# One core's slice of a sparse-attention and pooling trunk: inputs stored in the order in which the transfers read them

## The chip, the cores and the metric

The kernel runs on all 8 cores of one Trainium2 chip. Each core computes 128 of the 1024 tokens and needs no word from another core during the run; it gets its own rolled copy of x and a copy of all weights in device memory (HBM). The metric is the device time in microseconds of the slowest core. Cores 0 to 3 lie on one die, 4 to 7 on the other.

## The reference, cut to what matters

One layer and a last norm, all in float32, with S = D = 1024:

```python
h = rmsnorm(x, norm1_g)
proj = h @ w_in                       # q, three pairs of k and v, gates, pool input, merge gates
k_cmp, v_cmp = compress_kv(k_c, ...), compress_kv(v_c, ...)
a = nsa_attention(q, k_cmp, v_cmp, k_s, v_s, k_w, v_w, nsa_gates) @ w_attn_proj
b = pool_mixer(u_pool, w_pool, pool_scale) @ w_pool_proj
x = x + (merge[..., 0, :] * a + merge[..., 1, :] * b) @ w_out
h = rmsnorm(x, norm2_g)
x = x + square(relu(h @ w_ff1)) @ w_ff2          # D_FF = 4096
out = rmsnorm(x, final_g)
```

A core needs keys and values of all earlier tokens, so each core reads the whole of x (transposed, features on partitions), projects keys and values for all 1024 tokens, and does the rest for its own 128 tokens only.

## The kernel before

**How a product is made.** TensorE works on float32r operands. To keep float32 accuracy, each operand is split into a high part (a copy rounded to float32r) and a low part (what is left), and a product is three matmuls: high by high, high by low, low by high (helper `three`, L1260 to L1262; the same by hand for the first keys, L1303). ScalarE (ACT) makes the high parts (L590 for weights, L602 for x), VectorE (DVE) the low parts (L404 for weights, L851 for x). So each piece of x or of a weight goes from HBM by DMA to a raw tile, then through ACT, then through DVE, and then to TensorE (PE).

**The pieces.** x is a tile of 128 partitions by 8 k tiles by 1024 tokens. It is loaded in 9 pieces (`PIECES`, `load_x`, L488 to L490): the first k tile as two halves of 512 tokens, then seven whole k tiles. A weight panel is 128 partitions by 4 quarters; a quarter (two k tiles of 512 columns) is one transfer of 512 KB, 4 KB on each partition. The two key panels PKA and PKB have narrower quarters (256 KB), and their first quarter comes in two halves of 128 KB, numbered 0 and 4 (`HALF_OF_0`). The value panel PV has quarters of 280 KB. There are 29 panels in all; the 26 wide ones (104 quarters) lie in `w_panels`, and `panel_src` (L133) names the source of each quarter.

**How the sources lie before.** `x_t` is [128, 8, 1024] in HBM, so a transfer of one k tile reads 128 rows of 4 KB (2 KB for a half) that lie 32 KB apart. `w_panels` is [26, 128, 4, 1024]: a quarter reads 128 rows of 4 KB, 16 KB apart. `w_k` is [2, 128, 4, 512]: rows of 2 KB (1 KB for a half), 8 KB apart. `w_v` is [128, 4, 560]: rows of 2240 bytes, 8960 bytes apart. `mask`, `w1`, `w_pool`, `ident`, `x_own` and `gain_out` are each read whole, as one block of HBM.

**What orders the work.** Each engine runs its instructions in the order in which the program lists them, and nothing is reordered. Nearly all transfers are issued by SyncE (SP) on one queue. Only the column constants, the first half quarter of PKB and the second of PKA are issued by ACT on a second queue (L630, L633). SP issues the first half quarter of PKA, four pieces of x, a quarter of PKA, two pieces of x, and so on; then the rest of PKB, the value panel, the query panel PQ and tables, all without a wait for a tile. From there each quarter of a wide panel waits until its place in one of seven raw slots is free (`load_quarter`, L492 to L508): three merge panels (PM+1 to PM+3) wait for the last value product, the mixer panels (PAB, PAB+1) for the slot that they take over, and from the first feed-forward panel on each quarter waits for the products of the panel seven places before it.

**The start.** PE runs matmuls on ones (L1297) until the first pieces are there. ACT then takes, in this order: the first half quarter of PKA (L590), both halves of x piece 0 (L602), the half quarter of PKB, the two squares of x (L609), the other half of PKA's first quarter, then for each further k tile its high part and its square. DVE takes the low parts (L851) and sums the squares (L858). PE does the PKA products of a k tile as soon as both parts of it are there.

**The middle and the end.** After the keys come values, queries and compression, then the scores and softmax (L940, L951, L701), the turned probabilities (L1555, copied to high and low parts by L590 `pth` and L1026), and, between them, the merge gates from raw panels (L1528). ACT splits the mixer panel's first four quarters between those copies. Then mixer, output projection and eight blocks of feed-forward follow, each fed by panels through ACT and DVE.

Of the kernel before, what the change touches and what calls it, by code (L numbers as in the profile page):

```python
# [20 lines left out]
P = 128  # L21
S = 1024
D = 1024
KT = D // P
HALF = 512
# [16 lines left out]
VCOLS = 2 * P + NGATE  # L42
# [15 lines left out]
PKA, PKB, PV, PQ, PU, PM, PAB, PO, PF = 0, 1, 2, 3, 4, 5, 9, 11, 13  # L58
KCOLS = 2 * P
HALF_OF_0 = 4  # L60
FJ = FF // HALF
N_PAN = PF + 2 * FJ
# [25 lines left out]
def panel_cols(n):  # L88
    return {PKA: 2 * KCOLS, PKB: 2 * KCOLS, PV: 2 * VCOLS}.get(n, 2 * HALF)


def part_of(n, j):

    if n <= PKB and j in (0, HALF_OF_0):
        return 0, slice(j // 4 * KCOLS, (j // 4 + 1) * KCOLS)
    return j, slice(0, panel_cols(n))
# [14 lines left out]
def build_program(nc):  # L111

    def dram_in(name, shape):
        return nc.dram_tensor(name, shape, F32, kind="ExternalInput").ap()

    x_t = dram_in("x_t", [P, KT, S])
    x_own = dram_in("x_own", [P, D])
    mask_in = dram_in("mask", [P, S + P + CP])
    cols_in = dram_in("cols", [P, C_COLS])
# [5 lines left out]
    w1_in = dram_in("w1", [P, 2, PAIRS, 2, HD])  # L125
    w2_in = dram_in("w2", [HD, 3 * HD])
    w_pool_in = dram_in("w_pool", [P, 4, P])
    w_v_in = dram_in("w_v", [P, 4, 2 * VCOLS])
    w_k_in = dram_in("w_k", [2, P, 4, 2 * KCOLS])
    w_pan_in = dram_in("w_panels", [N_PAN - PQ, P, 4, 2 * HALF])  # L130
    out = nc.dram_tensor("out", [P, D], F32, kind="ExternalOutput").ap()

    def panel_src(n, j):  # L133
        return w_k_in[n, :, part_of(n, j)[0], part_of(n, j)[1]] if n <= PKB else w_v_in[:, j, :] if n == PV else w_pan_in[n - PQ, :, j, :]

    ctx = ExitStack()
    with ctx:
# [27 lines left out]
        x_raw = at("x_raw", [P, KT, S], U[0])  # L165
# [139 lines left out]
        x_ld = [sem(f"x_ld{i}") for i in range(KT + 1)]  # L305
# [176 lines left out]
        @block.sync  # L482
        def _(sp):
            def load_early(n, j):
                q, w = part_of(n, j)
                sp.dma_start(raw_of(n)[:, q, w], panel_src(n, j)).then_inc(early_ld[n][j], 16)

            def load_x(i):  # L488
                k, tokens = PIECES[i]
                sp.dma_start(x_raw[:, k, tokens], x_t[:, k, tokens]).then_inc(x_ld[i], 16)  # L490

            def load_quarter(n, j):  # L492
                if n == PU:

                    sp.wait_ge(chid_mm, 2)
                    sp.wait_ge(kw_mm, 4)
                elif n == PM:
                    wait_quarter_free(sp, PQ, j)
                elif PM < n < PAB:
                    sp.wait_ge(v_mm, TT - FAR)  # L500
                elif n >= PAB:
                    if n <= PF:
                        wait_quarter_free(sp, n - 5, j)
                    elif n <= PF + 2:
                        sp.wait_ge(pv_mm, GROUPS * NB)
                    else:
                        wait_quarter_free(sp, n - 7, j)
                sp.dma_start(raw_of(n)[:, j], panel_src(n, j)).then_inc(raw_ld[raw_slot(n)][j], 16)  # L508

            load_early(PKA, 0)  # L510
            load_x(0)
            load_x(1)
            load_x(2)
            for j in range(1, 4):
                load_x(2 * j + 1)
                load_early(PKA, j)
                load_x(2 * j + 2)
            for j in (HALF_OF_0, 1, 2, 3):
                load_early(PKB, j)
            sp.dma_start(ident[:], ident_in).then_inc(tables_ld, 16)  # L520
            sp.dma_start(pe_sb[:], pe_in).then_inc(tables_ld, 16)
            for j in range(4):
                load_early(PV, j)
            for j in range(4):
                load_quarter(PQ, j)
            sp.dma_start(w2[:], w2_in).then_inc(w2_ld, 16)
            sp.dma_start(w_pool[:], w_pool_in).then_inc(w2_ld, 16)
            sp.dma_start(mask[:], mask_in).then_inc(mask_ld, 16)
            sp.dma_start(halo_ok[:], halo_ok_in).then_inc(halo_ld, 16)
            sp.wait_ge(ka_mm, 4)  # L530
            sp.dma_start(w1[:], w1_in).then_inc(w1_ld, 16)
            for j in range(4):
                load_quarter(PM, j)

            sp.wait_ge(k_lo_done, 8)
            sp.dma_start(inv_count[:], inv_count_in).then_inc(count_ld, 16)
            for j in range(4):
                load_quarter(PU, j)
            for n, j in ORDER[ORDER.index((PM + 1, 0)):ORDER.index((PF, 0))] + \
                    [(n, j) for n in range(PF, N_PAN) for j in range(4)]:  # L540
                if (n, j) == (PF, 0):

                    sp.wait_ge(slc_top, HEADS)
                    sp.wait_ge(win_top, 2 * HEADS)
                    sp.dma_start(xo[:], x_own).then_inc(xo_ld, 16)
                load_quarter(n, j)
                if (n, j) == (PF + 3, 3):
                    sp.wait_ge(turned, GROUPS * NB)
                    sp.dma_start(gain_out[:].rearrange("p h n -> p (h n)"), gain_out_in).then_inc(gain_ld, 16)
            for h in range(2):  # L550
                sp.wait_ge(y_done[h], 1)
                cut = Y_CUTS[h]
                sp.dma_start(out[:, cut], y_out[:, cut]).then_inc(out_st, 16)
            sp.wait_ge(out_st, 32)
# [1181 lines left out]

def panels_by_rows(w):

    return w.reshape(-1, P, w.shape[1]).transpose(1, 0, 2).reshape(P, 4, -1)


def lay_out(x, norm1_g, w_in, cmp_pe, cmp_w1, cmp_w2, w_attn_proj, w_pool, pool_scale, w_pool_proj, w_out, norm2_g,
            w_ff1, w_ff2, final_g):

    w = w_in[0]
    kv = HEADS * HD
    gate = kv + 6 * P
    pool = gate + NGATE
    merge = pool + 4 * P

    kc, vc, ks, vs, kw, vw = (w[:, kv + P * i:kv + P * (i + 1)] for i in range(6))
    w_k = np.stack([panels_by_rows(np.concatenate(two, axis=1)) for two in ((kc, vc), (ks, kw))])
    panels = [panels_by_rows(w[:, 0:kv]), panels_by_rows(w[:, pool:merge])]
    panels += [panels_by_rows(w[:, merge + HALF * m:merge + HALF * (m + 1)]) for m in range(4)]
    mixers = np.concatenate([w_pool_proj[0], w_attn_proj[0]], axis=0)
    panels += [panels_by_rows(mixers[:, HALF * h:HALF * (h + 1)]) for h in range(2)]
    panels += [panels_by_rows(w_out[0][:, HALF * h:HALF * (h + 1)]) for h in range(2)]
    for kind, j in FF_ORDER:
        cut = slice(HALF * j, HALF * (j + 1))
        panels.append(panels_by_rows(w_ff1[0][:, cut] if kind == "up" else w_ff2[0][cut]))  # L1760

    w1 = cmp_w1[0].reshape(2, 2, PAIRS, P, HD).transpose(3, 0, 2, 1, 4)
    w2 = np.concatenate([cmp_w2[0, 0], cmp_w2[0, 0], cmp_w2[0, 1]], axis=1)

    pe = np.concatenate([cmp_pe[0], np.roll(cmp_pe[0], -1, axis=1)], axis=2).transpose(2, 0, 1)[:, :, ::2]
    pe = np.stack([pe.reshape(P, 2, 2, PAIRS).transpose(0, 1, 3, 2)] * GROUPS, axis=3)
    shared = {
        "ident": np.eye(P, dtype=np.float32),
        "gain_out": np.ascontiguousarray(np.broadcast_to(final_g, (P, D))),
        "pe": np.ascontiguousarray(pe),  # L1770
        "w1": np.ascontiguousarray(w1),
        "w2": np.ascontiguousarray(w2),
        "w_pool": np.ascontiguousarray(w_pool[0].transpose(1, 0, 2)),
        "w_v": np.ascontiguousarray(panels_by_rows(np.concatenate([vs, vw, w[:, gate:pool]], axis=1))),
        "w_k": np.ascontiguousarray(w_k),
        "w_panels": np.ascontiguousarray(np.stack(panels)),
    }
    maps = []
    for core in range(CORES):
        mask, inv_count, halo_ok, has_block = core_constants(core)  # L1780
        rolled = np.roll(x[0], S - (core + 1) * P, axis=0)
        x_t = np.ascontiguousarray(rolled.T.reshape(KT, P, S).transpose(1, 0, 2))
        cols = np.concatenate([norm1_g[0].reshape(KT, P).T, norm2_g[0].reshape(KT, P).T, pool_scale[0].reshape(4, P).T,
                               np.full((P, 1), EPS, np.float32), has_block[:, None]], axis=1)
        maps.append({**shared, "x_t": x_t,
                     "x_own": np.ascontiguousarray(rolled[S - P:]), "mask": mask, "inv_count": inv_count,
                     "halo_ok": halo_ok, "cols": np.ascontiguousarray(cols)})
    return maps
# [10 lines left out]
```

## Time and profile before

| what | us |
|---|---|
| median of 2 runs (lowest, highest) | 289.88 (289.32, 290.45) |
| the profiled execution, its time | 289.58 |
| its span (slowest core, first to last instruction) | 287.8 |
| spans of the 8 cores | 283.7 to 287.8 |
| PE busy, share of the span | 274.3, 95% |
| DVE busy, ACT busy | 239.5, 189.5 |
| DMA moved | 66.18 MB, mean 230 GB/s |

The time exceeds the span by 1.8 us in the profiled execution. PE busy counts the matmuls on ones at the start as well. Of the 66 MB, 54.5 MB are the 104 quarters of the wide panels and 4.2 MB are x.

### The profile page before, as it was taken

The page shows a single profiled execution, that of the slowest core. Times are in us where ns is not written, and L with a number is a line of the kernel's source. Part 1 is how long each engine was busy: PE and PEld are TensorE (multiplying, and loading weights), DVE is VectorE, ACT ScalarE, POOL GpSimd, SP SyncE. Part 2 cuts the span into 40 slices and gives each one's busy share as a digit, 9 for nine tenths or more (in the row PEclk, how much of TensorE's full clock was granted, in tenths as well). Part 3 has the DMA queues.
Part 4 walks back from the last instruction along what each step waited for, and adds up shares of the span by engine and source line. Part 5 has one row for each costly group of instructions (what it writes and reads, how often), then busy time and mean ns, then how long its engine had stood idle before and what let it go on. Part 6 is the DMA issues. An engine that isn't in the chain of part 4 may idle for free.

```text
span 287.8 us, 3925 instructions; the slowest of 8 cores (283.7 to 287.8 us)
## 1 busy us (share of the span) xinstructions
PE 274.3 (95%) x1381; PEld 219.7 (76%) x1381; DVE 239.5 (83%) x375; ACT 189.5 (66%) x303; POOL 8.7 (3%) x17
## 2 busy tenths in 40 slices
PE   7799999999999999898999999999999999999992
PEld 7477889889999866575567777876888888888782
DVE  0289969997678895998978769999998988989884
ACT  2689852655637456967575676776885965957633
POOL 0000000000000090000000000000000000000000
PEclk9999999999999999999999999999999999999999
DMA  6999950188207999930797199999999999993001
GB/s 126 272 366 329 320 212 3 19 248 271 84 0 189 350 262 342 336 130 1 237 323 245 28 321 285 315 301 359 340 325 323 334 329 344 362 347 144 2 0 74
DMA packets 20115, 66.18 MB, mean 230 GB/s; under 512 B 2624, under 2 KB 3456, under 8 KB 19968
## 3 DMA queue, kind: packets, MB, share of 16 engines
q1 hardware_dynamic: 19664, 65.66, 69.8%
q10 hardware_dynamic: 432, 0.27, 0.6%
q8 instruction: 11, 0.18, 0.3%
q14 instruction: 8, 0.07, 0.1%
HBM read 65.40 MB, written 0.52 MB: 229 GB/s over the span
## 4 chain that ended last, share of the span: by engine, by line
PE 61%; DVE 15%; DMA 11%; ACT 5%; issue 4%; SPq 3%; ACTq 0%; DVEq 0%
PE ps L1260 15%; PE ps L1261 15%; PE ps L1262 15%; DMA w_raw<-w_panels 7%; PE ps L1528 5%; DMA x_raw<-x_t 4%; DVE cmp_in L893 3%; SPq L508 3%; PE ps L1555 2%; DVE sq_acc L858 2%; DVE w_lo L404 2%; PE ps L1567 2%; PE ps L1399 1%; ACT w_hi L590 1%; DVE x_lo L851 1%
## 5 line engine op out<-in xcount | busy, mean ns | idle before, releaser
L404 DVE TENSOR_TENSOR w_lo<-w_raw,w_hi 128x1024 fp32r<-128x1024 f32 x92 | 107.9, 1221 | 3.3 <-ACT w_hi L590 3.2
L590 ACT ACTIVATE w_hi<-w_raw 128x1024 fp32r<-128x1024 f32 x92 | 90.9, 1053 | 4.7 <-PE ps L1262 2.8
L1260 PE MATMUL ps<-w_hi,hTh 128*128 128x512 f32 (+1 forms) x68 | 26.2, 386 | 0.3 <-DVE hTl L1207 0.3
L1260 PE MATMUL ps<-w_hi,x1Th 128*128 128x512 f32 x64 | 26.2, 410 | 0.0
L1261 PE MATMUL ps<-w_lo,hTh 128*128 128x512 f32 (+1 forms) x68 | 26.1, 384 | 0.0
L1262 PE MATMUL ps<-w_hi,hTl 128*128 128x512 f32 (+1 forms) x68 | 25.8, 379 | 0.0
L701 ACT ACTIVATE prob<-prob,shift 128x1024 f32<-128x1024 f32 (+2 forms) x24 | 18.4, 769 | 11.0 <-DVE shift L966 6.6
L1262 PE MATMUL ps<-w_hi,x1Tl 128*128 128x512 f32 x64 | 25.3, 396 | 0.0
L1261 PE MATMUL ps<-w_lo,x1Th 128*128 128x512 f32 x64 | 25.2, 394 | 0.0
L1026 DVE TENSOR_TENSOR ptl<-ps,pth 128x512 fp32r<-128x512 f32 x26 | 17.5, 687 | 6.8 <-ACT pth L590 6.8
L590 ACT ACTIVATE pth<-ps 128x512 fp32r<-128x512 f32 (+1 forms) x28 | 16.5, 595 | 9.8 <-PE ps L1555 9.6
L1528 PE MATMUL ps<-w_raw,own_f 128*128 128x512 f32 x48 | 22.2, 594 | 0.2 <-DVE top L940 0.2
L1555 PEld LDWEIGHTS ps<-ident_sb,prob 128*128 128x128 f32 (+1 forms) x112 | 13.6, 138 | 6.8 <-issue 3.2
L851 DVE SCALAR_TENSOR_TENSOR x_lo<-x_raw,cols_sb,x_hi 128x1024 fp32r<-128x1024 f32 (+1 forms) x9 | 10.4, 1163 | 8.9 <-ACT sq L609 8.9
L1555 PE MATMUL ps<-ident_sb,prob 128*128 128x128 f32 (+1 forms) x112 | 16.5, 273 | 0.4 <-DVE prob L986 0.4
L590 ACT ACTIVATE hTh<-ps 128x512 fp32r<-128x512 f32 x8 | 4.8, 599 | 17.4 <-PE ps L1669 17.4
L1260 PEld LDWEIGHTS ps<-w_hi,hTh 128*128 128x128 f32 x68 | 12.8, 188 | 3.8 <-DVE hTl L1207 0.8
L1528 PEld LDWEIGHTS ps<-w_raw,own_f 128*128 128x128 f32 x48 | 8.8, 189 | 8.1 <-issue 6.9
L1262 PEld LDWEIGHTS ps<-w_hi,hTl 128*128 128x128 f32 x68 | 12.8, 188 | 2.7
L1261 PEld LDWEIGHTS ps<-w_lo,hTh 128*128 128x128 f32 x68 | 12.8, 188 | 2.5
L1260 PEld LDWEIGHTS ps<-w_hi,x1Th 128*128 128x128 f32 x64 | 12.0, 188 | 3.1 <-DVE w_lo L404 0.6
L1262 PEld LDWEIGHTS ps<-w_hi,x1Tl 128*128 128x128 f32 x64 | 12.1, 188 | 2.9
(221 smaller groups left out, 595.3 us busy)
## 6 DMA issues: line engine op xcount, KB each, us to landing
w_raw<-w_panels SPq DMA_DIRECT2D x104, 512.0 KB, 18.2
x_raw<-x_t SPq DMA_DIRECT2D x7, 512.0 KB, 10.4
w_v_raw<-w_v SPq DMA_DIRECT2D x4, 280.0 KB, 11.5
w<-w SPq DMA_DIRECT2D x1, 1024.0 KB, 7.4
w_ka_raw<-w_k SPq DMA_DIRECT2D x3, 256.0 KB, 10.8
w_kb_raw<-w_k SPq DMA_DIRECT2D x3, 256.0 KB, 12.0
mask_sb<-mask SPq DMA_DIRECT2D x1, 608.0 KB, 13.5
x_raw<-x_t SPq DMA_DIRECT2D x2, 256.0 KB, 7.0
```

The costliest lines, as they stand in the source:

```text
L404: eng.tensor_tensor(lo_of(n)[:, q, w], raw_of(n)[:, q, w], hi_of(n)[:, hi_at(n, q), w].bitcast(F32), ALU.subtract).then_inc(lo_done, 1)
L508: sp.dma_start(raw_of(n)[:, j], panel_src(n, j)).then_inc(raw_ld[raw_slot(n)][j], 16)
L590: return nc.scalar.activation(dst, src, ACT.Copy)
L701: return nc.scalar.activation(row, row, ACT.Exp, scale=slope(h), bias=shift[:, h, branch:branch + 1], accum_out=esum[:, h, branch:branch + 1])
L851: dve.scalar_tensor_tensor(x_lo[:, k, tokens], x_raw[:, k, tokens], cols[:, C_G1 + k:C_G1 + k + 1], x_hi[:, k, tokens].bitcast(F32), ALU.m ...
L893: dve.tensor_tensor(cmp_in[ROWS[s], b, :, g, 0:CP], src[:, :, :, s].rearrange("d c l -> d l c"), row[:, :, :, s].rearrange("d c l -> d l c ...
L1026: dve.tensor_tensor(to, turn_bank(B)[0:n], pth[0:n, B % TURN_BUFS].bitcast(F32), ALU.subtract).then_inc(pt_lo, 1)
L1260: nc.tensor.matmul(dst, a_hi, b_hi, start=first, stop=False, skip_group_check=True)
L1261: nc.tensor.matmul(dst, a_hi, b_lo, start=False, stop=False, skip_group_check=True)
L1262: return nc.tensor.matmul(dst, a_lo, b_hi, start=False, stop=last, skip_group_check=True)
L1528: last = nc.tensor.matmul(merge_bank(m), own_f[:, k], pan(raw_of(PM + m), PM + m, j, s), start=k == 0, stop=k == KT - 1, skip_group_check= ...
L1555: last = nc.tensor.transpose(turn_bank(B)[0:n, r * P:(r + 1) * P], prob[:, r, col:col + n], ident[:])
```

## The change

The host stores x, the key panels, the value panel and the wide panels in another order, so that the bytes of each single transfer lie in one block of HBM: `x_t` becomes `x_0` (two blocks of 256 KB) and `x_rest` (seven of 512 KB), `w_k` becomes `w_k_0` (blocks of 128 KB) and `w_k_rest` (256 KB), `w_v` and `w_panels` get the quarter ahead of the partition. In a block, partition p's row follows that of partition p - 1. What lands in SBUF, which transfers there are, their sizes, their order and queues, all waits and all other instructions stay as they are.

```diff
-    x_t = dram_in("x_t", [P, KT, S])
+    x_0 = dram_in("x_0", [2, P, HALF])
+    x_rest = dram_in("x_rest", [KT - 1, P, S])
...
-    w_v_in = dram_in("w_v", [P, 4, 2 * VCOLS])
-    w_k_in = dram_in("w_k", [2, P, 4, 2 * KCOLS])
-    w_pan_in = dram_in("w_panels", [N_PAN - PQ, P, 4, 2 * HALF])
+    w_v_in = dram_in("w_v", [4, P, 2 * VCOLS])
+    w_k_0 = dram_in("w_k_0", [2, 2, P, KCOLS])
+    w_k_rest = dram_in("w_k_rest", [2, 3, P, 2 * KCOLS])
+    w_pan_in = dram_in("w_panels", [N_PAN - PQ, 4, P, 2 * HALF])
...
     def panel_src(n, j):
-        return w_k_in[n, :, part_of(n, j)[0], part_of(n, j)[1]] if n <= PKB else w_v_in[:, j, :] if n == PV else w_pan_in[n - PQ, :, j, :]
+        if n <= PKB:
+            return w_k_0[n, j // 4] if j in (0, HALF_OF_0) else w_k_rest[n, j - 1]
+        return w_v_in[j] if n == PV else w_pan_in[n - PQ, j]
...
-                sp.dma_start(x_raw[:, k, tokens], x_t[:, k, tokens]).then_inc(x_ld[i], 16)
+                sp.dma_start(x_raw[:, k, tokens], x_0[i] if i < 2 else x_rest[k - 1]).then_inc(x_ld[i], 16)
...
 def panels_by_rows(w):
-    return w.reshape(-1, P, w.shape[1]).transpose(1, 0, 2).reshape(P, 4, -1)
+    return w.reshape(4, -1, P, w.shape[1]).transpose(0, 2, 1, 3).reshape(4, P, -1)
...
-        "w_k": np.ascontiguousarray(w_k),
+        "w_k_0": np.ascontiguousarray(w_k[:, 0].reshape(2, P, 2, KCOLS).transpose(0, 2, 1, 3)),
+        "w_k_rest": np.ascontiguousarray(w_k[:, 1:]),
...
-        x_t = np.ascontiguousarray(rolled.T.reshape(KT, P, S).transpose(1, 0, 2))
+        x_t = rolled.T.reshape(KT, P, S)
...
-        maps.append({**shared, "x_t": x_t,
+        maps.append({**shared, "x_0": np.ascontiguousarray(x_t[0].reshape(P, 2, HALF).transpose(1, 0, 2)),
+                     "x_rest": np.ascontiguousarray(x_t[1:]),
```

## Rows read from the trace of the kernel before

**Rows 1.** The page: busy times, DMA slices and the chain that ended last.
```profile
PE 274.3 (95%) x1381; PEld 219.7 (76%) x1381; DVE 239.5 (83%) x375; ACT 189.5 (66%) x303; POOL 8.7 (3%) x17
...
GB/s 126 272 366 329 320 212 3 19 248 271 84 0 189 350 262 342 336 130 1 237 323 245 28 321 285 315 301 359 340 325 323 334 329 344 362 347 144 2 0 74
...
PE 61%; DVE 15%; DMA 11%; ACT 5%; issue 4%; SPq 3%; ACTq 0%; DVEq 0%
```
**Rows 2.** Spans of two cores, and core 7's chain of waits: the two longest DMA pieces.
```profile
core 6: 283.7 us, clock 0.997
core 7: 287.8 us, clock 0.999
...
2.11 10.44 DMA x_raw<-x_t
...
93.52 20.32 DMA w_raw<-w_panels
```
**Rows 3.** Core 7, DVE and ACT at the start (start, us, what, idle before).
```profile
7.33 0.72 ACT L602 ACTIVATE x_hi<-x_raw,cols_sb 128x512 fp32r<-128x512 f32 x1 [3.39 <-DMA x_raw<-x_t]
9.56 0.72 ACT L602 ACTIVATE x_hi<-x_raw,cols_sb 128x512 fp32r<-128x512 f32 x1 [1.51 <-DMA x_raw<-x_t]
12.57 1.15 ACT L602 ACTIVATE x_hi<-x_raw,cols_sb 128x1024 fp32r<-128x1024 f32 x1 [0.64 <-DMA x_raw<-x_t]
14.78 1.28 DVE L851 SCALAR_TENSOR_TENSOR x_lo<-x_raw,cols_sb,x_hi 128x1024 fp32r<-128x1024 f32 x1 [1.44 <-ACT sq L609]
```
**Rows 4.** Core 6, the same instructions.
```profile
5.88 0.72 ACT L602 ACTIVATE x_hi<-x_raw,cols_sb 128x512 fp32r<-128x512 f32 x1 [1.47 <-DMA x_raw<-x_t]
7.83 0.72 ACT L602 ACTIVATE x_hi<-x_raw,cols_sb 128x512 fp32r<-128x512 f32 x1 [1.23 <-DMA x_raw<-x_t]
12.30 1.28 DVE L851 SCALAR_TENSOR_TENSOR x_lo<-x_raw,cols_sb,x_hi 128x1024 fp32r<-128x1024 f32 x1 [0.69 <-ACT sq L609]
```
**Rows 5.** Core 7 by stretches: length, busy by engine, clock, DMA share and GB/s.
```profile
2.40:8.00 5.60, 4.74 (x34) 4.36 (x32) 0.43 (x1) 2.20 (x4) 0.00 (x0) 1.00 0.86 160
8.00:14.00 6.00, 4.30 (x16) 2.70 (x17) 2.08 (x4) 3.85 (x8) 0.00 (x0) 1.00 0.96 293
13.00:35.00 22.00, 21.55 (x93) 17.05 (x93) 19.97 (x22) 19.69 (x25) 0.89 (x1) 1.00 1.01 341
16.00:18.00 2.00, 1.72 (x8) 1.10 (x8) 1.80 (x3) 1.00 (x2) 0.00 (x0) 1.00 1.05 409
38.00:40.00 2.00, 2.00 (x10) 1.65 (x10) 1.93 (x6) 0.56 (x2) 0.00 (x0) 1.00 0.97 377
114.00:135.00 21.00, 19.15 (x95) 13.69 (x95) 18.73 (x39) 17.54 (x30) 0.00 (x0) 1.00 0.50 176
200.00:250.00 50.00, 49.68 (x222) 40.18 (x222) 46.42 (x48) 39.31 (x46) 0.00 (x0) 1.00 1.00 334
```
**Rows 6.** Core 6, one of the same stretches.
```profile
114.00:135.00 21.00, 20.18 (x94) 14.04 (x93) 20.05 (x48) 15.56 (x28) 0.00 (x0) 1.00 0.36 110
```
**Rows 7.** Core 7, ACT in the middle: the two waits for a panel.
```profile
113.86 1.06 ACT L590 ACTIVATE w_hi<-w_raw 128x1024 fp32r<-128x1024 f32 x1 [1.47 <-DMA w_raw<-w_panels]
120.25 1.06 ACT L590 ACTIVATE w_hi<-w_raw 128x1024 fp32r<-128x1024 f32 x1 [0.37 <-DMA w_raw<-w_panels]
```
**Rows 8.** Core 7, tile w_raw (ns, first and last start), all ACT waits on it, issue to landing.
```profile
L508 SPq DMA_DIRECT2D w_raw<-w_panels x104: 327/807/4991, 20.4 to 250.5; - x104
L590 ACT ACTIVATE w_hi<-w_raw x92: 1041/1052/1075, 42.1 to 275.2; 128x1024 fp32r<-128x1024 f32 x92
...
ACT w_hi L590 <- DMA w_raw<-w_panels: 1.8, 2, 1.5
...
DMA to landing us min/median/max: 3.9/18.2/22.8
```
**Rows 9.** The DMA view: two issues, KB each, median us to landing.
```profile
x_raw<-x_t SPq DMA_DIRECT2D x2, 256.0 KB, 7.0
...
w_ka_raw<-w_k SPq DMA_DIRECT2D x1, 128.0 KB, 2.7
```
**Rows 10.** Core 7, SP's first issue and its first of the feed-forward panels (start, us).
```profile
0.74 0.39 SPq L486 DMA_DIRECT2D w_ka_raw<-w_k  x1
...
163.21 0.80 SPq L508 DMA_DIRECT2D w_raw<-w_panels  x2
```

## The prediction

> **What bounds the kernel now.** The busy shares come first: PE works through 95% of the span, DVE through 83%, and the chain that ended last is 61% PE, 15% DVE and only 11% DMA [rows 1]. A change that touches transfers alone can give back no more than the places where a transfer is what the chain waits for. So the chain in order of time was read next, for its DMA pieces. Two are long [rows 2]: 10.44 us at 2.11, which is the third piece of x (the first whole k tile), and 20.32 us at 93.52, which is the first quarter of the first mixer panel. Everything else in the chain is PE, DVE or ACT.
>
> The first place is the start. On core 7, ACT takes the first piece of x at 7.33 after 3.39 us of idle time, the second after 1.51, the third at 12.57 after 0.64, and each of these waits ended with a landing of x [rows 3]. From the third piece on, DVE's low parts begin at 14.78, and from then on ACT, DVE and PE run nearly without a gap: 13 to 35 has PE at 21.55 of 22.00 [rows 5]. So the start of the third low part is a good clock for the front. Its meaning is seen from a second core. Core 6 starts it at 12.30 [rows 4], 2.48 us earlier, and its span is 283.7 against 287.8 [rows 2], 4.1 us shorter. Same program, same work: a landing that comes earlier is passed on to the end.
>
> The rest of the 4.1 us, 1.6, is at the second place. On core 7, ACT waits 1.47 us for a mixer quarter at 113.86 and 0.37 at 120.25 [rows 7], and as it also copies the turned probabilities, PE stands with it: 114 to 135 has PE at 19.15 of 21.00 on core 7 and at 20.18 on core 6 [rows 5, 6]. These two are all of ACT's waits for a wide panel in the run, 1.8 us [rows 8]. Afterwards panels are ahead: the last quarter is issued at 250.5 and lands, by the median of 18.2 us, at 268.7, while ACT takes it at 275.2 [rows 8].
>
> **The change, part by part.** It removes, adds and moves no instruction; it changes the addresses from which rows are read. Its whole effect is the time that a transfer takes. What tells that is GB/s over the DMA share in a row of the stretches view, the speed while the engines are busy [rows 5]. From 2.4 to 8 it is 160 / 0.86 = 186, from 8 to 14 it is 293 / 0.96 = 305, in the feed-forward stretch 334 / 1.00 = 334. From 38 to 40, where the transfers are the end of mask and w1, both blocks already, it is 377 / 0.97 = 389. Against this stands 16 to 18: x at 32 KB and w_ka at 8 KB pitch, 409 / 1.05 = 390. So rows far apart can run as fast as blocks do; only the first 6 us are slow by a factor of nearly two, with the 2 KB halves of x, 32 KB apart, and 1 KB rows of w_k. I take this slowness to lie, for its larger part, in those short rows at a wide pitch, because engines that are busy 86% of the time and move half as much wait inside their transfers and not for descriptors.
>
> *Front.* Up to the end of the third piece of x, 3 x 128 KB of w_k and 256 + 256 + 512 KB of x are read, 1.44 MB. The first transfer (128 KB) lands 2.7 us after its issue [rows 9]; of that about 2.3 us is latency, an estimate, 128 KB at 334 GB/s taking 0.4. So the landing is 0.74 (the first issue [rows 10]) + 2.3 + 1.44 MB over the rate. The measured 2.11 + 10.44 = 12.55 gives 152 GB/s, which agrees with the row's 160. Bounds for the new rate: 152, no gain at all, from the row of this stretch, and 389, from the blocks in 38 to 40. I take 293, that of the next stretch with the same kind of reads, since two queues still mix 1 KB and 2 KB rows here. Then the third piece lands at 0.74 + 2.3 + 4.9 = 7.9, and the first one, with about 640 KB read, at 5.3. From the first piece ACT needs, without its waits, 14.78 - 7.33 - 1.51 - 0.64 = 5.3 us until DVE can start the third low part (core 6: 12.30 - 5.88 - 1.23 = 5.2): 10.6. From the third piece it is 14.78 - 12.57 = 2.2: 10.1. The later counts, 10.6, so core 7 gains 14.78 - 10.6 = 4.2 us; after that ACT's own work is late, no longer x. The slowest of eight cores will not have the best rate, so I enter 3.6. Bounds of this term: 0 at 152 GB/s, and at 389 GB/s the first piece at 4.7 and the third low part at 10.0, 4.8 us. Below nothing: the rival on the slower side.
>
> *Later x, keys, values, PQ.* All land while ACT, DVE and PE are behind: from 13 to 35 DVE has 19.97 and PE 21.55 of 22 us [rows 5]. Cost or gain nothing; the cover is that work, and it is gone only if a k tile (512 + 128 KB in about 2.9 us of DVE work, 225 GB/s) came slower than that.
>
> *Middle.* The 1.84 us of waits [rows 7] end with transfers that stand in a queue for 20.32 us [rows 2], in which the engines move the quarters ahead of them. Were blocks as much faster as 389 against 334, these 20 us would be 2.8 shorter and the wait gone: 1.6 us, the share that core 6 does not have. Were they not faster, nothing. I take the half, 0.8.
>
> *Feed-forward.* PE has 49.68 of 50.00 [rows 5]. A faster panel only waits longer in its slot. Nothing.
>
> Sum: 3.6 + 0.8 = 4.4 us off the profiled execution's 289.58 (287.8 of span and 1.8 around it): 285.2. The median of the runs is 289.88, 0.3 above, within what two runs differ.
>
> DMA: Bandwidth & Descriptors of the Trainium skill, section Latency and other measured facts, has a rule against this change: rows 512 KiB apart still copied at 207 of 214 GB/s, and only pitches of 2 MiB and more lost much. By it 8 to 32 KB apart costs nothing, and the time would be the first rival's; the row of 16 to 18, at 390, agrees with the rule, that of 2.4 to 8 does not. HBM Reference of the Trainium skill, section Specifications, gives about 358 GB/s to each of two cores that stream at once; by that, as an estimate, the queue's 20 us could shrink by 1.3 at most, and the sum would be 284.7, which no row here confirms, as single stretches run at 390.
>
> **The rivals.** *The pitch doesn't matter.* The rows stay 1, 2 and 4 KB, the transfers stay as many, and the slow first 6 us belong to the beginning of a run: all cores start, two queues mix, tables load. For it: 390 at a 32 KB pitch, and core 6, with the same layout, has its third piece 2 us earlier, so something other than the layout also sets it. Against it: the very first transfer, w_ka with 1 KB rows, landed in 2.7 us, no sign of a slow beginning, while 256 KB of x took 7.0 [rows 9]. Price: nothing is gained, 289.6 (288.8 to 290.4).
>
> *Both places go.* Blocks run at 389 throughout: the third low part at 10.0, and core 6's tail without the middle wait, 283.7 - 12.30 = 271.4, gives a span of 281.4 and a time of 283.2; with the 0.45 us that PE still idles from 13 to 35 [rows 5] gone as well, 282.7. For it: mask and w1. Against it: those ran when little else was queued.
>
> *Blocks are slower.* All 16 engines then read inside one block of 512 KB at once instead of over 2 MB, and if memory serves neighbouring addresses from fewer places, panels slow down. Price at 10% less (334 to 300): the middle queue's 20 us become 22, +2 on ACT's wait; in feed-forward, from the first issue at 163.21 [rows 10] to 268.7, 105 us of transfers become 10.5 longer, of which 275.2 - 268.7 = 6.5 are cover, +4.0; sum 289.6 + 6.2 = 295.8. It decides from 6.5 / 105 = 6% on, that is below 314 GB/s; the middle pays from the first percent. Against it: 389 for blocks.
>
> **How the numbers follow.** Forecast 285.2, with 283.0 to 287.5 for its own unknowns (the rate at the front from 220 to 389, the middle from 0 to 1.6): 45%. The pitch doesn't matter: 30%. Both places go: 13%. Blocks are slower: 7%. The last 5% are gains between the first two, 287.5 to 288.8. A measurement of this kernel can tell about 2%, 5.8 us, so faster means below 284.1: all of the third case and a third of the forecast's, 0.28. Slower means above 295.7: 0.06, most of the last rival. Within: 0.66. The range for 8 in 10 reaches from 282.5, below which only part of the third case lies, to 290.4, which takes in the first rival and leaves out the last.
>
> **What would show it.** Right: from 2.4 to 8 the speed (GB/s over share) rises from 186 to near 300; ACT's waits for x before its third piece shrink from 5.5 us in sum to under 3; DVE's third low part starts near 10.6 on core 7 and on all cores within a microsecond of it; the cores' spans draw together near 283.4; from 200 to 250 nothing changes for PE. The middle step is right if the wait at 113.86 is about halved. Wrong: a first x piece that still lands after 7, with the speed there below 220, is the first rival; a feed-forward stretch below 314 GB/s with ACT waiting for panels is the last.

## The result, and the profile after

| | before | after |
|---|---|---|
| median of the runs side by side, us | 289.19 | 286.81 |
| profiled execution: time, longest span, us | 289.58, 287.8 | 285.76, 284.0 |
| spans of the 8 cores, us | 283.7 to 287.8 | 283.2 to 284.0 |

The ratio of after to before is 0.9911, 95% interval 0.9881 to 0.9942: 0.9% faster, the same by the bound of 2%. A second measurement, in another job, gave 0.9863 (0.9814 to 0.9911). All spans and ratios below leave out cores whose granted clock was lowered for a whole run (below 0.98); two kernels had so few undisturbed runs that they stand without a ratio.

The page of after answers to [rows 1] and, in its last line, to the ACT row of [rows 8]. Lines after L490 have moved by 4 (L590 is L594, L851 is L855).

```profile
PE 273.9 (96%) x1381; PEld 220.7 (78%) x1381; DVE 239.5 (84%) x375; ACT 189.4 (67%) x303; POOL 9.1 (3%) x17
...
GB/s 169 300 348 308 314 208 3 78 255 269 28 9 272 305 347 346 343 10 9 277 327 204 79 281 320 328 348 342 348 302 313 332 360 338 339 335 151 2 0 75
...
PE 68%; DVE 18%; ACT 6%; issue 4%; DMA 2%; SPq 0%; ACTq 0%; DVEq 0%
...
L594 ACT ACTIVATE w_hi<-w_raw 128x1024 fp32r<-128x1024 f32 x92 | 90.9, 1053 | 2.9 <-PE ps L1266 2.8
```

Transfers were 11% of the chain [rows 1] and are 2%. ACT's 92 high parts of wide panels waited 1.8 us for landings and wait for none now. The chain's only long transfer that is left is the second piece of x, on core 5 (start, us, what):

```profile
1.65 6.37 DMA x_raw<-x
```

Core 7 at the start, as [rows 3]:

```profile
6.25 0.72 ACT L606 ACTIVATE x_hi<-x_raw,cols_sb 128x512 fp32r<-128x512 f32 x1 [2.32 <-DMA x_raw<-x]
7.96 0.72 ACT L606 ACTIVATE x_hi<-x_raw,cols_sb 128x512 fp32r<-128x512 f32 x1 [0.98 <-DMA x_raw<-x]
10.24 1.14 ACT L606 ACTIVATE x_hi<-x_raw,cols_sb 128x1024 fp32r<-128x1024 f32 x1
12.43 1.28 DVE L855 SCALAR_TENSOR_TENSOR x_lo<-x_raw,cols_sb,x_hi 128x1024 fp32r<-128x1024 f32 x1 [0.69 <-ACT sq L613]
```

ACT waits 3.3 us for x (5.5 before) and no longer for the third piece; the third low part starts at 12.43 instead of 14.78. Over the eight cores it starts between 11.6 and 12.5 (12.3 to 14.8 before). Core 7 by stretches, as [rows 5], with 88 to 114 added, where before had 302 at a share of 0.97:

```profile
2.40:8.00 5.60, 5.60 (x35) 5.60 (x34) 0.42 (x1) 2.29 (x5) 0.00 (x0) 1.00 0.91 228
8.00:14.00 6.00, 5.55 (x25) 3.97 (x23) 3.66 (x6) 5.89 (x9) 0.00 (x0) 1.00 1.02 302
88.00:114.00 26.00, 25.41 (x136) 19.87 (x135) 22.40 (x52) 15.56 (x37) 7.25 (x10) 1.00 0.99 327
114.00:135.00 21.00, 20.18 (x94) 14.03 (x93) 20.04 (x48) 15.55 (x28) 0.00 (x0) 1.00 0.30 101
200.00:250.00 50.00, 50.00 (x225) 40.47 (x224) 46.45 (x47) 38.46 (x45) 0.00 (x0) 1.00 1.00 333
```

The speed (GB/s over share) from 2.4 to 8 is 228 / 0.91 = 251 (186 before); from 88 to 114 it is 330 (311); from 200 to 250 it is 333 (334). PE has 20.18 in the middle stretch, as core 6 had before [rows 6]. The first stretch falls into two halves that behave differently. Core 7 before, then after:

```profile
2.00:5.00 3.00, 3.00 (x21) 3.00 (x20) 0.43 (x1) 1.79 (x3) 0.00 (x0) 1.00 0.90 170
5.00:8.00 3.00, 2.14 (x17) 1.75 (x16) 0.00 (x0) 0.67 (x1) 0.00 (x0) 1.00 0.79 153
```
```profile
2.00:5.00 3.00, 3.00 (x17) 3.00 (x15) 0.42 (x1) 1.79 (x3) 0.00 (x0) 1.00 0.81 166
5.00:8.00 3.00, 3.00 (x22) 3.00 (x22) 0.00 (x0) 0.77 (x2) 0.00 (x0) 1.00 1.00 294
```

From 2 to 5, while the small first pieces of x and w_k are read, the change gave little on this core (189 and 205) and nothing in the mean of the eight (218 and 205). From 5 to 8 the speed rose from 194 to 294 here, from 225 to 299 in the mean. Last, the spans. First before, the six cores that [rows 2] leave out:

```profile
core 0: 287.4 us, clock 0.999
core 1: 284.0 us, clock 0.995
core 2: 284.0 us, clock 0.999
core 3: 287.4 us, clock 0.998
core 4: 284.9 us, clock 0.996
core 5: 285.3 us, clock 0.996
```

And after, all eight:

```profile
core 0: 283.8 us, clock 0.997
core 1: 283.4 us, clock 0.998
core 2: 283.2 us, clock 0.999
core 3: 283.9 us, clock 0.999
core 4: 283.9 us, clock 0.997
core 5: 284.0 us, clock 0.997
core 6: 283.6 us, clock 0.996
core 7: 283.8 us, clock 0.999
```

Read them as pairs: 0 and 1, 2 and 3, 4 and 5, 6 and 7. Before, three of the four pairs end 3.4 to 4.1 us apart, one core near 284 and its neighbour near 287.5; after, none by more than 0.7. Which core of a pair is late changes from run to run. In 48 runs of the kernel before, taken beside the experiments, the spans of two neighbours go against each other (correlations of -0.66 to -0.77), those of any other two cores do not go together (within 0.30 of zero), and 95% of the pairs end over 1 us apart. The time of the kernel is that of the slowest late core. The Trainium skill's HBM Reference, section Specifications (TRN2), has the two cores of a pair share one memory's bandwidth; that the spans of neighbours, and only theirs, go against each other fits it.

### The profile page after: what moved, and what is told of

Read it like the earlier page. It is cut to its first block, busy times and chain, and to the rows that moved or that the text cites. A ratio compares the mean times of both kernels' runs of the same rounds, so it can differ in the third digit from the quotient of the medians.

```text
span 284.0 us, 3925 instructions; the slowest of 8 cores (283.2 to 284.0 us)
## 1 busy us (share of the span) xinstructions
PE 273.9 (96%) x1381; PEld 220.7 (78%) x1381; DVE 239.5 (84%) x375; ACT 189.4 (67%) x303; POOL 9.1 (3%) x17
## 4 chain that ended last, share of the span: by engine, by line
PE 68%; DVE 18%; ACT 6%; issue 4%; DMA 2%; SPq 0%; ACTq 0%; DVEq 0%
PE ps L1264 16%; PE ps L1265 16%; PE ps L1266 15%; PE ps L1532 5%; PE ps L1559 3%; DVE cmp_in L897 3%; PE ps L1493 2%; DVE sq_acc L862 2%; DMA x_raw<-x 2%; DVE w_lo L408 2%; PE ps L1392 2%; DVE prob L990 2%; PE ps L1571 2%; ACT w_hi L594 2%; PE ps L1403 1%
## 5 line engine op out<-in xcount | busy, mean ns | idle before, releaser
L594 ACT ACTIVATE w_hi<-w_raw 128x1024 fp32r<-128x1024 f32 x92 | 90.9, 1053 | 2.9 <-PE ps L1266 2.8
L594 ACT ACTIVATE pth<-ps 128x512 fp32r<-128x512 f32 (+1 forms) x28 | 16.5, 596 | 10.2 <-PE ps L1559 9.8
L594 ACT ACTIVATE hTh<-ps 128x512 fp32r<-128x512 f32 x8 | 4.8, 599 | 17.4 <-PE ps L1673 17.4
L855 DVE SCALAR_TENSOR_TENSOR x_lo<-x_raw,cols_sb,x_hi 128x1024 fp32r<-128x1024 f32 (+1 forms) x9 | 10.4, 1163 | 6.6 <-ACT sq L613 6.6
L1264 PEld LDWEIGHTS ps<-w_hi,hTh 128*128 128x128 f32 x68 | 12.8, 188 | 3.8 <-DVE hTl L1211 0.8
L1266 PEld LDWEIGHTS ps<-w_hi,hTl 128*128 128x128 f32 x68 | 12.8, 188 | 2.7
L1265 PEld LDWEIGHTS ps<-w_lo,hTh 128*128 128x128 f32 x68 | 12.8, 188 | 2.6
## 6 DMA issues: line engine op xcount, KB each, us to landing
w_kb_raw<-w_k_rest SPq DMA_DIRECT2D x3, 256.0 KB, 14.3
mask_sb<-mask SPq DMA_DIRECT2D x1, 608.0 KB, 15.6
```

The source lines that it names most:

```text
L594: return nc.scalar.activation(dst, src, ACT.Copy)
L855: dve.scalar_tensor_tensor(x_lo[:, k, tokens], x_raw[:, k, tokens], cols[:, C_G1 + k:C_G1 + k + 1], x_hi[:, k, tokens].bitcast(F32), ALU.m ...
L1264: nc.tensor.matmul(dst, a_hi, b_hi, start=first, stop=False, skip_group_check=True)
L1265: nc.tensor.matmul(dst, a_hi, b_lo, start=False, stop=False, skip_group_check=True)
L1266: return nc.tensor.matmul(dst, a_lo, b_hi, start=False, stop=last, skip_group_check=True)
```

## The experiments

The change has three parts that can be made one by one: x, w_k, and the panels (w_v and w_panels). For each kernel: the mean span of a core, the gap (by how much the two cores of a pair end apart, mean), both in us over all runs and with standard errors of 0.05 to 0.20; the ratio to the kernel before, run beside it, with its interval; and on how many of the 8 cores of its profiled execution ACT waited 0.2 us or more for a wide panel (4 in the kernel before). A late core ends about half a gap behind the mean.

| job | kernel | span | gap | ratio (95%) | cores that wait |
|---|---|---|---|---|---|
| 1 | before | 285.4 | 2.2 | 1 | |
| 1 | x alone | 284.8 | 2.3 | 0.9985 (0.9969 to 1.0002) | 4 |
| 1 | panels alone | 285.0 | 1.6 | 0.9974 (0.9944 to 1.0003) | 0 |
| 1 | x, w_k and wide panels + 256 bytes | 285.3 | 0.7 | - | 4 |
| 1 | all blocks, again | 283.7 | 0.5 | - | 0 |
| 2 | before | 285.9 | 2.5 | 1 | |
| 2 | w_k alone | 285.4 | 0.8 | 0.9951 (0.9923 to 0.9980) | 4 |
| 2 | x and w_k | 284.8 | 0.8 | 0.9928 (0.9902 to 0.9954) | 2 |
| 2 | all, one queue | 284.0 | 0.5 | 0.9894 (0.9869 to 0.9920) | 1 |
| 2 | all, PQ first | 288.4 | 1.9 | 1.0058 (1.0037 to 1.0078) | 0 |
| 3 | before | 285.8 | 2.7 | 1 | |
| 3 | x and panels | 284.9 | 1.9 | 0.9945 (0.9924 to 0.9967) | 0 |
| 3 | w_k and panels | 284.9 | 0.5 | 0.9908 (0.9889 to 0.9928) | 0 |
| 3 | w_k + 256 bytes | 285.8 | 1.4 | 0.9967 (0.9949 to 0.9985) | 6 |
| 4 | before | 286.1 | 3.0 | 1 | |
| 4 | all, once more | 284.1 | 0.5 | 0.9863 (0.9814 to 0.9911) | 1 |

**x alone as blocks.** x is the larger part of what the prediction's front counts on.

```diff
-                sp.dma_start(x_raw[:, k, tokens], x_t[:, k, tokens]).then_inc(x_ld[i], 16)
+                sp.dma_start(x_raw[:, k, tokens], x_0[i] if i < 2 else x_rest[k - 1]).then_inc(x_ld[i], 16)
```

> Only x is stored as blocks; key, value and wide panels lie as before. Theory 1 (the pitch of x slows the front, that of the panels the middle): the front's share alone, third low part at 11.5 to 12.5 on all cores, 2.3 us off the slowest core, the waits of ACT for the first mixer quarters stay (1.5 us in sum on the cores that have them); time 287.0, ratio 0.992. Theory 2 (the panels' pitch slows everything that shares the HBM, the front only by chance): no change, third low part up to 14.8, ratio 0.999.

Measured: ratio 0.9985, the number of theory 2. A core is 0.6 us earlier in the mean, and from 5 to 8 the speed is 270 (mean of eight cores; 225 before), but the gap stays at 2.3 and with it the time. The third low part still starts anywhere from 11.8 to 14.2, so theory 1 had the front wrong.

**Panels alone as blocks.**

```diff
-        ... else w_v_in[:, j, :] if n == PV else w_pan_in[n - PQ, :, j, :]
+        ... else w_v_in[j] if n == PV else w_pan_in[n - PQ, j]
```

> Only the value panel and the wide panels are stored as blocks; x and the key panels lie as before. Theory 1: the front stays (third low part from 12.3 to 14.8 by core), the wait at the first mixer quarter goes; the slowest core gains 1.5 us, time 287.7, ratio 0.995. Theory 2: the slowest core gains nearly all, 2.6 us, ratio 0.991. Theory 3 (nothing but the front counts, the middle wait is its echo): ratio 1.000 with the wait still there.

Measured: ratio 0.9974 (from two runs, with 1 inside its interval), gap 1.6, and no core waits for a wide panel any more. That is 0.4 us of the mean, with the front unchanged (third low part 12.0 to 14.6): theory 1 in kind, with less gain than its 0.995.

**Pitches kept, but 256 bytes wider.** x, w_k and the wide panels stay rows apart, at 32 KB, 8 KB and 16 KB plus 256 bytes; w_v stays as it was. The diff shows w_k's part.

```diff
-    w_k_in = dram_in("w_k", [2, P, 4, 2 * KCOLS])
+    w_k_in = dram_in("w_k", [2, P, 8 * KCOLS + 64])
```

> The layout of before with each row group 256 bytes longer: x rows 32 KB + 256 apart, w_k 8 KB + 256, wide panels 16 KB + 256; nothing is in one block. If it is the power of two in the pitch that hurts, this gains as much as blocks do: ratio 0.991, third low part at 11.5 to 12.5 on all cores. If it is that the bytes of a transfer do not lie together, nothing changes: ratio 1.000, spans from 283.7 to 287.8 by core.

Measured: neither of the two. The gap is 0.7 without the blocks, but the mean hardly moves, four cores still wait for a panel, and the third low part starts at 12.8 to 14.3, with no core at 12.5 or before. That speaks for the round pitches, and not the distance between rows, as what sets one core behind the other; neither the speed of the front nor the wait in the middle goes with it.

**The whole change again, beside these.**

> The changed kernel once more, beside the three kernels that change one part. If the gain is the layout's, the ratio to the kernel before is again 0.988 to 0.994, all cores' spans lie within 1 us of 284.0, and DVE's third low part of x starts at 11.5 to 12.5 on every core. If the first comparison owed its 0.9% to the chip it ran on, the ratio is 0.997 to 1.003 and the kernel before shows no core above 285 here either.

Measured: span 283.7, gap 0.5, as in the result, beside a kernel before with 285.4 and 2.2. The third low part starts at 11.1 to 12.6.

From here the theory was this, W where an expectation names it: the pitch of w_k sets one core of each pair back.

**w_k alone as blocks.**

```diff
-        return w_k_in[n, :, part_of(n, j)[0], part_of(n, j)[1]] if n <= PKB else ...
+        if n <= PKB:
+            return w_k_0[n, j // 4] if j in (0, HALF_OF_0) else w_k_rest[n, j - 1]
```

> Only the two key panels are stored as blocks. So far: with x alone as blocks the two neighbouring cores 0 and 1, 2 and 3, 4 and 5, 6 and 7 still end 2.3 us apart, with the wide panels alone 1.6, with everything as blocks 0.5, with every pitch 256 bytes longer 0.5. Theory W (the 8 KB pitch of w_k is what sets one core of a pair back): pair difference near 0.5, slower core of a pair 1.5 to 2 us earlier than before, ratio 0.993. Theory P (every pitched stream does it; one that is left suffices): pair difference 2.2, as before, ratio 0.999.

Measured: ratio 0.9951 and gap 0.8, nearer to W than to P; the late core gains about 1.3 us and not 1.5 to 2. (For the wider pitches the table has 0.7 over all runs, where the expectation says 0.5.) Two megabytes of 66 give about half of what the whole change gives, though the front's speed does not rise. The stretches of the pair 6 and 7 show what happens. Core 6 before, then core 7 before (its 2.4 to 8 is in [rows 5]: 160 at 0.86):

```profile
2.40:8.00 5.60, 5.60 (x37) 5.51 (x36) 0.42 (x1) 2.54 (x5) 0.00 (x0) 1.00 0.88 236
14.00:24.00 10.00, 9.94 (x45) 7.89 (x44) 9.40 (x10) 8.07 (x9) 0.00 (x0) 1.00 0.95 252
```
```profile
14.00:24.00 10.00, 9.55 (x41) 7.17 (x40) 8.63 (x9) 9.01 (x11) 0.00 (x0) 1.00 1.01 356
```

Core 6's chain has a quarter of w_k under way through most of that time (start, us, what):

```profile
7.82 15.64 DMA w_ka_raw<-w_k
```

Cores 6 and 7 with w_k alone as blocks:

```profile
2.40:8.00 5.60, 5.60 (x34) 5.56 (x32) 0.42 (x1) 2.14 (x4) 0.00 (x0) 1.00 0.92 183
14.00:24.00 10.00, 9.97 (x44) 7.90 (x43) 9.40 (x10) 9.18 (x11) 0.00 (x0) 1.00 0.99 328
```
```profile
2.40:8.00 5.60, 5.60 (x37) 5.51 (x36) 0.42 (x1) 2.25 (x4) 0.00 (x0) 1.00 0.94 185
14.00:24.00 10.00, 9.96 (x44) 7.88 (x43) 9.40 (x10) 9.29 (x11) 0.00 (x0) 1.00 1.00 328
```

Before, the two cores start at speeds of 268 and 186, and from 14 to 24, where the leader waits for more of w_k, they run at 265 and 352. With w_k as blocks both start at 199 and 197 and go on at 331 and 328. Nobody is faster at the start; the pair is level. Over all cores, the speeds of two neighbours from 2.4 to 8 differ by 50, 58 and 47 GB/s (mean of four pairs) before, with x alone and with the panels alone, and by 9 here. In the other kernels with w_k as blocks it is 7 to 24.

**x and w_k as blocks**, the two edits above together.

> x and the key panels as blocks, value and wide panels as before, so the first 20 us read blocks only. Theory F (what comes first decides which core of a pair falls back, and the rest follows): pair difference near 0.5, third low part at 11.1 to 12.6 on all cores, ratio 0.992. Theory P: wide panels still pitched, pair difference stays at 1.5 to 2.3 with the wait at the first mixer quarter on one core of each pair, ratio 0.997.

Measured: ratio 0.9928, gap 0.8, third low part at 11.8 to 13.4: nearer to theory F. The mean is 0.7 us less than with w_k alone, so x's blocks do give time once the pairs are level.

**All blocks, but on one queue.** ACT's two half quarters of the key panels move to SP, behind x's second piece, to see whether the two queues mixing slow x.

```diff
-            for n, j in ((PKB, 0), (PKA, HALF_OF_0)):
-                q, w = part_of(n, j)
-                nc.scalar.dma_start(raw_of(n)[:, q, w], panel_src(n, j)).then_inc(early_ld[n][j], 16)
...
             load_x(1)
+            load_early(PKB, 0)
+            load_early(PKA, HALF_OF_0)
```

> The changed kernel with the two half quarters that ACT issues (PKB's first and PKA's second, 128 KB each) moved to SP's queue behind x's second piece; ACT then issues the columns only. If the packets of two queues that alternate on each DMA engine are what slows the first 6 us: x's first piece lands at 4.3 (before this edit 4.5 to 6.8), the second near 5.3, third low part at 10.8, time 1 us shorter than the changed kernel's. If not: x's first piece gains only the 0.3 us that 128 KB less take, ACT waits for the half quarter of PKB instead, time within 0.5 us of the changed kernel's.

Measured: no different from the whole change (0.9894; span 284.0, gap 0.5). From 2 to 5 the speed is 165 in the mean, not above the 205 of two queues. x's first piece does come earlier, the rest later. Core 5, ACT and DVE:

```profile
5.22 0.72 ACT L608 ACTIVATE x_hi<-x_raw,cols_sb 128x512 fp32r<-128x512 f32 x1 [1.07 <-DMA x_raw<-x]
7.09 0.72 ACT L608 ACTIVATE x_hi<-x_raw,cols_sb 128x512 fp32r<-128x512 f32 x1 [1.14 <-DMA x_raw<-x]
...
10.62 1.15 ACT L608 ACTIVATE x_hi<-x_raw,cols_sb 128x1024 fp32r<-128x1024 f32 x1 [1.16 <-DMA x_raw<-x_rest]
...
12.82 1.29 DVE L854 SCALAR_TENSOR_TENSOR x_lo<-x_raw,cols_sb,x_hi 128x1024 fp32r<-128x1024 f32 x1 [1.96 <-ACT sq L615]
```

The first piece is taken at 5.22 (5.99 on core 5 of after), but the third is then waited for, and the third low part is at 12.82 (12.51). Over the eight cores it starts at 12.0 to 13.0 (11.6 to 12.5 in after). That the bytes ahead of it set its time, and not their order, fits this.

**All blocks, PQ's first two quarters ahead of everything.** 1 MB in rows of 4 KB, as two blocks, takes the place of x in the first microseconds.

```diff
+            for j in range(2):
+                load_quarter(PQ, j)
             load_early(PKA, 0)
             load_x(0)
```

> The changed kernel with two quarters of the query panel (512 KB each, 4 KB rows in blocks) issued ahead of everything else on SP's queue; the same transfers, two of them earlier. Asked is whether the slow first 6 us belong to x's first pieces or to the beginning of a run. If to the beginning: the stretch from 2 to 5 us, now mostly those quarters, has a speed (GB/s over DMA share) below 230 again, and x's first pieces behind them run at 300. If to x's short rows: 2 to 5 us has 300 or more, and the first pieces of x are as slow behind them as before. In both, the third low part of x comes 2 to 4 us later than 12.0, and the time is 1.5 to 3.5 us longer than the changed kernel's.

Measured: 0.6% slower than before, 4.4 us more in the mean span than the kernel above (1.5 to 3.5 were expected), and the third low part at 15.6 to 18.7 (14 to 16). Part of that may be TensorE's: it stood idle for longer while x was late, and the mean granted clock from 8 to 14 is 0.55 to 0.80 on its cores, where every core of the whole change has 1.00; so both levels, 1.2 and 2.4 GHz, occur there. What was wanted is the speed of the first stretch. Core 6, then core 7:

```profile
2.00:5.00 3.00, 3.00 (x20) 3.00 (x19) 0.00 (x0) 1.49 (x2) 0.00 (x0) 1.00 0.96 298
5.00:8.00 3.00, 1.16 (x11) 0.96 (x9) 0.00 (x0) 0.00 (x0) 0.00 (x0) 1.00 0.78 201
```
```profile
2.00:5.00 3.00, 3.00 (x17) 3.00 (x16) 0.00 (x0) 1.49 (x2) 0.00 (x0) 1.00 0.84 202
5.00:8.00 3.00, 2.03 (x13) 1.83 (x12) 0.00 (x0) 0.00 (x0) 0.00 (x0) 1.00 0.84 227
```

That is 310 and 240 from 2 to 5, then 258 and 270. Over the eight cores the speed from 2 to 5 is 240 to 357, mean 284, against 169 to 247, mean 205, in the whole change. From 5 to 8, when the small pieces follow, the mean is 255, against 299. No core is below 230 from 2 to 5, so the beginning of a run is not slow for everything. The small pieces are slow where they come, in blocks too: more as the expectation has it for short rows, though not every core reaches its 300. Their rows are 1 and 2 KB against 4, their transfers 128 and 256 KB against 512; which of the two counts was not separated.

The gap is back, at 1.9, though w_k and all else that was changed lies in blocks: from 2 to 5 the even cores run at 297 to 357, the odd ones at 240 to 256. So the pitch of w_k is not the only thing by which a pair can fall apart. What does it here was not found.

**Everything but w_k as blocks.**

```diff
+        return w_k_in[n, :, part_of(n, j)[0], part_of(n, j)[1]] if n <= PKB else w_v_in[j] if n == PV else w_pan_in[n - PQ, j]
```

> x, w_v and w_panels as blocks, w_k still in rows 8 KB apart. Theory W (the pitch of w_k sets one core of each HBM pair back): the cores of a pair end 1.5 to 2.4 us apart, and the ratio to the kernel before is 0.994 to 0.998, since the mean of the spans falls by about 1 us and the slower core stays. Theory A (any two of the three parts do it, the parts add up): pair difference 0.5 to 1.0 us and ratio 0.991 to 0.993, as the whole change.

Measured: ratio 0.9945, gap 1.9: theory W. Without w_k most of the gap is back, and about half of the time; the late core still gains 1.4 us, where W let it stay. In ratios the parts add up: 0.15% for x, 0.26% for the panels and 0.49% for w_k, one by one, are the 0.9% of the result, within their intervals.

**Everything but x as blocks.**

> w_k, w_v and w_panels as blocks, x still in rows 16 KB apart. Theory W: pair difference below 0.9 us, ratio 0.991 to 0.994; x's own blocks are worth at most 0.3% beside them. The prediction's theory (x carries the gain, 3.6 of 4.4 us): ratio 0.996 to 0.999, and the third low part of x no earlier than 13 us on the later core of a pair.

Measured: ratio 0.9908, gap 0.5: theory W again, and against the prediction's. (x's rows lie 32 KB apart, not 16 as the expectation says.) The third low part stands at 12.8 to 13.5 on all cores. This kernel also has a twin for the middle. On core 7 of w_k alone and core 7 of w_k and panels ACT runs alike within 0.03 us from 15 to 110.21; then it comes to the first mixer quarter. First with w_k alone, below it with w_k and the panels:

```profile
110.21 0.60 ACT L593 ACTIVATE pth<-ps 128x512 fp32r<-128x512 f32 x1 [0.68 <-PE ps L1558]
112.89 1.06 ACT L593 ACTIVATE w_hi<-w_raw 128x1024 fp32r<-128x1024 f32 x1 [2.08 <-DMA w_raw<-w_panels]
```
```profile
110.21 0.60 ACT L593 ACTIVATE pth<-ps 128x512 fp32r<-128x512 f32 x1 [0.68 <-PE ps L1558]
110.71 1.05 ACT L593 ACTIVATE w_hi<-w_raw 128x1024 fp32r<-128x1024 f32 x1
```

The spans are 287.2 and 285.1: the wait of 2.08 us goes to the end in full. Over the profiled executions of all kernels, 24 of 48 cores wait where the panels are rows apart, and 2 of 64 where they are blocks.

**w_k's pitch alone 256 bytes wider**, the diff of the padded kernel for w_k only.

> Only w_k's rows are moved from 8192 to 8448 bytes apart, nothing is a block. Theory P (it is the round pitch of 8 KB, at which rows fall together in the memory): pair difference 0.6 to 1.0 us and ratio 0.993 to 0.997, as with w_k alone as blocks. Theory R (it is that rows lie apart at all): pair difference 2.0 to 2.5 us and ratio 0.999 to 1.001.

Measured: gap 1.4 and ratio 0.9967, a gap that neither theory P nor R expects, and a ratio at the weaker end of P's. The trace tells where the rest of the gap lies. From 2.4 to 8 the speeds of two neighbours differ by 11 in the mean (50 before), as with blocks, so the wider pitch does level the start. But the third low part comes late on every core, at 13.1 to 14.5, and the mean span stays at 285.8; on six cores the mean granted clock from 8 to 14 is 0.76 to 0.91 as well. In the profiled execution the odd cores end 1.6 to 2.3 us behind their neighbours, and they are the ones that wait for wide panels: 1.1 to 3.1 us, the even ones at most 0.4. Core 7 in the middle:

```profile
113.28 1.06 ACT L593 ACTIVATE w_hi<-w_raw 128x1024 fp32r<-128x1024 f32 x1 [0.80 <-DMA w_raw<-w_panels]
118.95 1.06 ACT L593 ACTIVATE w_hi<-w_raw 128x1024 fp32r<-128x1024 f32 x1 [1.01 <-DMA w_raw<-w_panels]
```

So the round pitch goes with the unequal start; what is left of the gap here sits mostly in the middle. Why the odd cores are the ones that wait was not settled.

**The whole change once more.**

> The whole change once more, to tell from the run without x's blocks (ratio 0.9908, mean span of a core 284.9 us, pair difference 0.50 us) what x's blocks are worth beside the rest. Theory X (x's rows make the front 0.6 to 1.0 us earlier on every core): mean span 283.8 to 284.2 us, ratio 0.987 to 0.9895. Theory N (beside w_k and the panels, x's layout is worth nothing): mean span 284.6 to 285.1 us, ratio 0.990 to 0.9925.

Measured: mean span 284.1, theory X, and ratio 0.9863, below X's range; the kernel before had its largest gap, 3.0, in that job. x's blocks are worth about 0.7 us beside the rest, taken from two jobs. No kernel here is measurably faster than the whole change.

## Why the prediction was right, and where it was not

Forecast 285.2 within 282.5 to 290.4, most chance on within 2%: the median is 286.81 and the change is within 2%. Of the forecast 4.4 us, the profiled executions show 3.8 (289.58 to 285.76), the medians 2.4 to 3.1.

*Front: the place right, the size too large, the cause half wrong.* Entered 3.6. Core 7's third low part gained 14.78 - 12.43 = 2.35, and the slowest core of after has it at 12.5. The step that failed is "I take 293, that of the next stretch": core 7 moved 228 GB/s there. So the first piece was there at 6.25 and not at 5.3; the second, for which no wait was entered, was waited for 0.98 us; with ACT's own 5.2 us behind the first piece, as worked out, that is 12.43 and not 10.6. The slowness was laid to "short rows at a wide pitch". Blocks took away the pitch and left the rows, and from 2 to 5 the speed did not rise (218 to 205 in the mean), while 4 KB rows in front of them ran at 284 there. What rose is the speed from 5 to 8, and there x's blocks alone give 270 where w_k's alone give 230. The first rival's beginning of a run is not borne out by that as the larger part (284 is still short of the 310 to 349 seen later), and its price, nothing gained, was wrong.

The prediction also put x and w_k into one rate, of which x is the larger part. Taken apart, x's blocks give 0.6 to 0.7 us of the mean span but hardly any time while the pairs are unequal (0.9985); what brought core 7 back to its neighbour was w_k.

Of the signs that were named, the spans drew together (283.2 to 284.0) and 200 to 250 stayed as it was. The speed from 2.4 to 8 (251, not near 300), ACT's waits for x (3.3 us, not under 3) and the third low part (12.43, not near 10.6) fell short.

*What the prediction read and did not follow.* It set core 7 beside core 6 and took the difference as the price of a late landing, which it was. It did not follow up why two cores with the same program differ, or see that the late cores were one of each pair. The rule of the Trainium skill that it weighed (DMA: Bandwidth & Descriptors, section Latency and other measured facts) finds little loss at 512 KiB between rows, and with 4 MiB a cure by 4 KiB more but none by 192 bytes. Here w_k's blocks in place of its 8 KB pitch gave the late core of a pair about 1.3 us, and 256 bytes more on three pitches closed the gap from 2.2 to 0.7, though the mean span stayed (285.3 after 285.4); for this kernel the measurement decides.

*Middle: the place right, the size too small, the ground wrong.* Entered 0.8, half of the wait. All 1.84 us are gone, on every core of the profiled execution: the tail behind the third low part went from 287.8 - 14.78 = 273.0 to 283.8 - 12.43 = 271.4 on core 7, the 271.4 that the second rival took from core 6. The panels' blocks do it, by themselves and in the twin. But not because blocks run at 389: from 88 to 114 the speed on core 7 rose from 311 to 330, 6%, and the wait was short enough for that. Within each job the kernels with panels in blocks are faster there than those with rows (means over eight cores: 322 to 324 against 307 to 313, 308 to 316 against 299 to 301, 317 to 319 against 299). Why, and why not from 200 to 250, stays open.

*Later x and feed-forward: nothing, as forecast.* From 200 to 250 PE has 50.00 of 50.00 and transfers run at 333 as before. So the rival with slower blocks, which needed a speed below 314 there, is out, and so is the second rival, which needed 389 throughout.

*Sum.* On core 7, 2.35 + 1.6 = 4.0 of its span of 287.8. The front's shortfall of 1.25 and the middle's surplus of 0.8 partly offset each other. That the total came close to the forecast is in part luck, and no proof of the steps.

What was not shown is the mechanism in the memory: that two cores meet at rows a round pitch apart is argued from the pairs, the padding and the blocks, and the gap with PQ first shows that it is not the only way. One core of a pair running alone was not tried.

## What to carry to other kernels

Read the spans of all cores before those of one: if cores with the same work end apart in pairs, look at what the pair may share, and judge a cure by the gap and the mean separately. A small tensor that every core reads in the first microseconds can matter more than the large one: here 2 MB of key weights in blocks gave about half of the gain, and the 54 MB of panels took away the wait in the middle. Price a gain at the start by what the start has been seen to give, not by the next stretch, and look at the start in short windows: one of 5.6 us hid two halves of which only the second gained.

## What the runs showed of the hardware that was not expected

Two neighbours whose programs start with rows of w_k 8 KB apart do not share the loss: one ran at 268 GB/s and the other at 186, and which of a pair ended late changed from run to run. With w_k as blocks both ran at 199 and 197, and the third low part came at 13.3 and 13.2 instead of 12.3 and 14.8. And from 2 to 5, with the small pieces of x and w_k first, the mean of eight cores is 165 to 218 GB/s in every one of these layouts, in rows, padded or in blocks; with 1 MB in 4 KB rows ahead of them it is 284. From 14 to 24 every core of the kernels with w_k as blocks has 310 to 349.
